# The k projection of the next head pair in the tail of the current one, in a two-layer RWKV and PEER backbone

**Trace summary.** How to read it: one execution, slowest core, us unless ns; L and a number is a source line. 1 busy time by engine, 2 the same in 40 slices (tenths; PEclk the granted TensorE clock), 3 DMA queues, 4 the chain that set the end, 5 groups by cost and what they waited for, 6 DMA issues and landing times. The chain is left out here.

```text
span 7249.4 us, 108340 instructions
## 1 busy us (share of the span) xinstructions
PE 5720.1 (79%) x43754; PEld 2831.8 (39%) x43754; DVE 3867.2 (53%) x9220; ACT 1142.5 (16%) x2805; POOL 2506.5 (35%) x2672
## 2 busy tenths in 40 slices
PE   6888888997757777777978888898966577777778
PEld 4676764454421111111246766654543211111112
DVE  4454547102698777754134545471048977777541
ACT  3242421001110000000032424210011100000000
POOL 0000000000257777777600000000004677777765
PEclk9999999998779999999998999999988899999999
DMA  2000010322889999999920000012127999999997
GB/s 90 15 22 15 22 29 21 122 87 78 286 310 406 409 409 409 407 405 409 386 81 17 19 15 21 23 28 67 50 76 286 337 409 409 409 409 407 406 387 308
DMA packets 672857, 1541.11 MB, mean 213 GB/s; under 512 B 57058, under 2 KB 318840, under 8 KB 672376
## 3 DMA queue, kind: packets, MB, share of 16 engines
q0 software_dynamic: 368640, 1342.34, 47.1%
q1 hardware_dynamic: 302960, 191.46, 8.9%
q10 hardware_dynamic: 776, 0.28, 0.0%
HBM read 1530.21 MB, written 3.67 MB: 212 GB/s over the span
## 5 line engine op out<-in xcount | busy, mean ns | idle before, releaser
L2000 PE MATMUL ps<-arena,w 128*32 128x512 f32 x5120 | 2273.8, 600 | 680.6 <-DMA arena<-peer_v,arena 671.1
L1887 DVE CUSTOM_DVE_ANT_0 arena<-arena,ps 128x1024 f32<-128x1024 f32 x1280 | 1536.9, 1221 | 796.0 <-DMA arena<-peer_u,arena 767.0
L1786 POOL DMA_INDIRECT arena<-peer_u,arena x1280 | 1220.1, 953 | 818.5 <-issue 317.4
L2000 PEld LDWEIGHTS ps<-arena,w 128*32 128x32 f32 x5120 | 457.5, 109 | 2473.9 <-DMA arena<-peer_v,arena 1641.9
L451 PE MATMUL ps<-h,w 128*128 128x512 f32 x4032 | 1172.5, 451 | 257.2 <-issue 137.2
L1798 POOL DMA_INDIRECT arena<-peer_v,arena x1280 | 1219.7, 953 | 432.1 <-issue 309.5
L451 PEld LDWEIGHTS ps<-h,w 128*128 128x128 f32 x4032 | 643.7, 198 | 786.1 <-issue 676.6
L607 PE MATMUL ps<-arena 64*64 64x64 f32 (+1 forms) x21376 | 765.2, 227 | 57.4 <-ACT arena L843 26.2
L607 PEld LDWEIGHTS ps<-arena 64*64 64x64 f32 x21376 | 738.0, 134 | 68.9 <-issue 39.1
L920 POOL COPY arena<-unit 128x640 f32<-128x640 f32 x32 | 23.1, 722 | 1855.5 <-POOLq L83 1854.5
L1948 ACT ACTIVATE arena<-arena 128x4 f32<-128x4 f32 x320 | 66.1, 207 | 2747.1 <-DVEq L1892 2747.1
(11 more groups left out here) (296 smaller groups left out, 4990.1 us busy)
## 6 DMA issues: line engine op xcount, KB each, us to landing
w<-w_in SPq DMA_DIRECT2D x132, 512.0 KB, 4.0
arena<-ada_w SPq DMA_DIRECT2D x24, 2048.0 KB, 10.8
w<-peer_wq SPq DMA_DIRECT2D x64, 512.0 KB, 10.0
arena<-peer_u,arena POOLq DMA_INDIRECT x1280, 15.7
arena<-peer_v,arena POOLq DMA_INDIRECT x1280, 15.7
w<-w_a_out SPq DMA_DIRECT2D x16, 512.0 KB, 4.0
w<-w_out SPq DMA_DIRECT2D x16, 512.0 KB, 4.2
w<-w_b_out SPq DMA_DIRECT2D x16, 256.0 KB, 2.7
```

The lines of the kernel that those rows point to most:

```text
L1786: eng.indirect_dma_start(ub[:, n % RING, :], None, ut, off).then_inc(u_in[n % RING], 16)
L1887: eng.tensor_tensor_reduce(ub[:, r, :], ub[:, r, :], token_rows[:, :], 1.0, 0.0, ALU.mult, ALU.add, hid[:, i:i + 1]).then_inc(u_free, 1)
L2000: mm = eng.matmul(sums[32 * j:32 * j + 32, c0:c0 + 512], wide[:, j, 32 * k:32 * k + 32], vb[:, r, c0:c0 + 512], start=(k == 0), stop=(k == ...
```

**Starting point.**

| what | value |
|---|---|
| median of 3 runs | 7256.28 us (7254.31 to 7260.08) |
| profiled execution | 7251.25 us, span 7249.4 us |
| PE, DVE, ACT, POOL busy | 79%, 53%, 16%, 35% |
| mean granted TensorE clock | 0.944 |
| one pass over a head pair (first parameter copy to the next pass's, mean of three passes) | 121.9 us |
| low-rank stage, layer 0: end of its last projection, end of its last activation | 100.7 us, 106.2 us |

**Computes.**

```python
def rwkv_mix(pa, s0, mu, w0, w2, a0, a2, g2, k_k, k_a, r_k, gn_g, gn_b):
    xa = pa + centred_shift(pa) * mu                  # pa = h @ w_in, columns r, k, v, w_lo, a_lo, g_lo
    r, k, v, w_lo, a_lo, g_lo = jnp.split(xa, [i1, i2, i3, i4, i5], axis=-1)
    w = -jax.nn.softplus(-(w0 + jnp.einsum('btdr,drc->btdc', jnp.tanh(w_lo), w2))) - 0.5
    decay = jnp.exp(-jnp.exp(w.astype(jnp.float32))).astype(dt)
    a = jax.nn.sigmoid(a0 + jnp.einsum('btdr,drc->btdc', a_lo, a2))
    g = jax.nn.sigmoid(g_lo) @ g2
    kk = (k * k_k) / norm(k * k_k)                    # per head
    k_dir = k * (1 + (a - 1) * k_a)
    ...
    s_fin, ys = lax.scan(step, s0.astype(dt), seqs)   # delta-rule state, both directions
    y = layernorm(ys[:, :, 0] + jnp.flip(ys[:, :, 1], axis=1), gn_g, gn_b, GN_EPS)
    return (y + bonus).reshape(Bn, T, A_WIDTH) * g, s_fin
```

**Patch.** The k projection leaves the head of a pass. It is made for the next pair in the tail of the current pass, in pieces of 1, 2, 2 and 3 blocks between the matmuls that are there, into `ps[1]`, which the head of the next pass reads. For the first pair it is made at the end of the low-rank stage. The k weights are thus loaded one pair further ahead. The products of the low-rank factors and the v projection take other PSUM tiles, and the final state is turned in `ps[0]`. The twelve one-column parameter copies of VectorE become four, of 3, 5, 1 and 3 columns, three of them strided.

```diff
     def wait_rwkv_weights(self, eng, l, hp, i):
-        eng.wait_ge(self.qkv_in[i], l * (16 * (KB + 1)) + (hp * 16 + 16))
+        loads = KB + 2 if i == 0 else KB + 1
+        eng.wait_ge(self.qkv_in[i], l * (16 * loads) + (hp * 16 + 16))
...
@@ stage_lowrank, SyncE and TensorE
+            eng.wait_ge(ahead, 1)
+            m.load_rwkv_weights(eng, l, 1, 0)
...
+            eng.wait_ge(padded, 4)
+            m.wait_rwkv_weights(eng, l, 0, 0)
+            project(eng, m, m.ps[1], 0, m.h).then_inc(ahead, 1)
@@ stage_rwkv, SyncE
-            for i in range(3):
-                eng.wait_ge(projected, i + 1)
+            for i in (1, 2):
+                eng.wait_ge(projected, i)
                 m.load_rwkv_weights(eng, l, hp + 1, i)
...
+            eng.wait_ge(ahead, 1)
+            m.load_rwkv_weights(eng, l, hp + 2, 0)
             eng.wait_ge(stored, 64)
@@ TensorE, head
-            m.wait_rwkv_weights(eng, l, hp, 0)
-            project(eng, m, m.ps[0], 0, m.h).then_inc(projected, 1)
             eng.wait_ge(small, 48)
-            za_product(eng, 0, 0, m.ps[3])
-            za_product(eng, 0, 1, m.ps[1])
-            za_product(eng, 1, 0, m.ps[2])
+            za_product(eng, 0, 0, m.ps[2])
+            za_product(eng, 0, 1, m.ps[0])
+            za_product(eng, 1, 0, m.ps[3])
             eng.wait_ge(sg, 1)
-            za_product(eng, 1, 1, m.ps[3])
+            za_product(eng, 1, 1, m.ps[2])
             m.wait_rwkv_weights(eng, l, hp, 1)
-            eng.wait_ge(sg, 2)
+            eng.wait_ge(padded, 3)
             project(eng, m, m.ps[1], 1, m.h).then_inc(projected, 1)
...
@@ TensorE, tail
             for e_ in range(2):
-                mm = per_head(eng, m.bank(2)[:, CH * e_:CH * e_ + CH], B.s_in[:, e_, :], m.unit[:, :])
+                mm = per_head(eng, m.ps[0][:, 768 + CH * e_:768 + CH * e_ + CH], B.s_in[:, e_, :], m.unit[:, :])
             mm.then_inc(f_turned, 1)
+            m.wait_rwkv_weights(eng, l, hp + 1, 0)
+            project(eng, m, m.ps[1], 0, m.h, range(0, 1))
             eng.wait_ge(y_out, 1)
             for c0, n in SEGMENTS:
+                if c0 > 0:
+                    eng.wait_ge(f_out, 1)
                 mm = eng.matmul(m.ps[0][:, c0:c0 + n], m.block[:, 6, :], ys[:, c0:c0 + n], start=True, stop=True)
             mm.then_inc(gsum, 1)
+            project(eng, m, m.ps[1], 0, m.h, range(1, 3))
             eng.wait_ge(gsq, 1)
             head_sums(eng, B.squares, gsum)
+            project(eng, m, m.ps[1], 0, m.h, range(3, 5))
             turn_wide(eng, 2)
+            project(eng, m, m.ps[1], 0, m.h, range(5, KB)).then_inc(ahead, 1)
@@ ScalarE
             def pad_in(i):
-                eng.wait_ge(projected, i + 1)
+                if i > 0:
+                    eng.wait_ge(projected, i)
                 eng.wait_ge(mixed, i + 1)
-                src = m.ps[i]
+                src = m.ps[(1, 1, 3)[i]]
@@ VectorE
-            for j, (i, r0) in enumerate(((0, R_MU), (0, R_MU + 8), (0, R_MU + 16), (0, R_W0), (0, R_W0 + 8), (0, R_A0),
-                                         (0, R_A0 + 8), (0, R_KK), (0, R_KA), (1, R_RK), (1, R_GNG), (1, R_GNB))):
-                j = j if j < 9 else j + 1
-                ch(eng.tensor_copy(par[:, j:j + 1], m.par[:, i, bass.ds(hp + r0, 1)]))
+            for j, i, r0, n in ((0, 0, R_MU, 3), (3, 0, R_W0, 5), (8, 0, R_KA, 1), (10, 1, R_RK, 3)):
+                src = m.par[:, i, bass.ds(hp + r0, 8 * n if n > 1 else 1)]
+                if n > 1:
+                    src = src.rearrange("p (a b) -> p a b", b=8)[:, :, 0]
+                ch(eng.tensor_copy(par[:, j:j + n], src))
```

More of the change, by code:

```diff
@@ L492, in stage_lowrank @@
     landed = [st.sem(f"w{i}") for i in range(3)]
-    projected, padded, mixed, dve = (st.sem(n) for n in ("projected", "padded", "mixed", "dve"))
+    projected, padded, mixed, dve, ahead = (st.sem(n) for n in ("projected", "padded", "mixed", "dve", "ahead"))
     m.used = 0
@@ L553, in stage_rwkv @@
     gsum, yc_ready, gsq, groot = s("y_summed"), s("y_centred"), s("y_squared"), s("gn_rooted")
-    q_ready, spread, widened = s("bonus_ready"), s("spread"), s("widened")
+    q_ready, spread, widened, ahead = s("bonus_ready"), s("spread"), s("widened"), s("ahead")
     B = mixing_buffers(m)
@@ L692, in _ @@
             eng.wait_ge(sg, 3)
-            project(eng, m, m.ps[2], 2, m.h, range(0, 4))
+            project(eng, m, m.ps[3], 2, m.h, range(0, 4))
             turn_wide(eng, 1)
-            project(eng, m, m.ps[2], 2, m.h, range(4, KB)).then_inc(projected, 1)
+            project(eng, m, m.ps[3], 2, m.h, range(4, KB)).then_inc(projected, 1)
             eng.wait_ge(sg, 4)
@@ L855, in _ @@
                     eng.wait_ge(za, 2 * e_ + i + 1)
-                    eng.activation((B.sig, B.rate)[i][e_], m.ps[((3, 1), (2, 3))[e_][i]][:, 0:T], ACT.Sigmoid,
+                    eng.activation((B.sig, B.rate)[i][e_], m.ps[((2, 0), (3, 2))[e_][i]][:, 0:T], ACT.Sigmoid,
                                    bias=par[:, 3 + 2 * i + e_:4 + 2 * i + e_]).then_inc(sg, 1)
@@ L908, in _ @@
             eng.wait_ge(f_turned, 1)
-            eng.activation(B.s_fin.rearrange("p e c -> p (e c)"), m.bank(2)[:, 0:P], ACT.Copy).then_inc(f_out, 1)
+            eng.activation(B.s_fin.rearrange("p e c -> p (e c)"), m.ps[0][:, 768:768 + P], ACT.Copy).then_inc(f_out, 1)
             eng.wait_ge(yc_ready, 1)
@@ L1126, in _ @@
             for i in range(3):
-                m.wait_rwkv_weights(eng, l, KB, i)
+                m.wait_rwkv_weights(eng, l, KB + 1 if i == 0 else KB, i)
             for n, b in enumerate(cols):
```

**Outcome.** Faster: a run takes 1.6% less time than it did.

The changed kernel takes 7140.17 us (median of 4 runs, 7137.23 to 7144.47) against 7257.76 us for the kernel before in the same comparison: ratio 0.984, 95% interval 0.9825 to 0.9854, 118 us less.

The account below looks back on a forecast made before the run. The prediction took the kernel as bound by each pass's own chain, sixteen passes with barriers: -7.7 us a pass, -123 in sixteen, plus 7 for the low-rank stage, gives -116, or 7140 us, range 7108 to 7180.

Parts of the forecast that it names:

- Head: Start of each pass: without the k projection there, the chain runs 9.5 us shorter, 10.1 saved less 0.6 given back.
- the sum of a pass: One pass of the loop over head pairs: -9.5 us at its start and +1.8 at its end, so -7.7 us.
- The first saving: Start of a pass: the copy-out no longer waits for the k projection, so the first sigmoid starts 10.1 us earlier.
- The give-back: Start of a pass: the low-rank products and the r projection take over TensorE's low clock, costing 0.6 us.
- Tail: End of each pass: the projection's blocks between the matmuls there cost 1.8 us, with 0.5 possibly gained in the transposes.
- one block unprotected: End of a pass: one block of the projection ahead of the sums over y delays them by 1.1 us.
- two against 1.74 us: End of a pass: two blocks set against the 1.74 us gap ahead of the head sums add 0.4 us.
- two against 1.28 us: End of a pass: two blocks set against the 1.28 us gap ahead of the transposes add 0.8 us.
- three behind the last transposes: End of a pass: the last three blocks of the projection hide under VectorE's closing operations.
- Low-rank stage: Before each layer's loop: the extra projection of 8.9 us, 5.5 of it in idle time, costs about 3.4 per layer.
- The way to a slower kernel: Low clock doubles 16 us of interleaved blocks and r projection, TensorE still late: +3 us a pass, about 7305; chance 0.03.

**Why the prediction was right, and where two sizes were off.**

**Main cause.** The k projection was the first link of the chain of a pass, and it stood at the place where TensorE starts late and on its low clock. With it gone from there, the low-rank products start 4.22 us into a pass instead of 15.07, and the r projection ends 9.0 us earlier. In the tail the same matmuls run in gaps and cost 1.6 us. The rest of the pass is nearly unchanged (9.0 us ahead at the end of the r projection, 9.2 at the copy of y), so 7.66 us a pass and 122.5 us in sixteen is what is left; the kernel went from 7257.76 to 7140.17 us. The parameter copies have no visible part in it. Made alone they gave a ratio of 1.0001 (0.9992 to 1.0011), and the changed kernel with its twelve copies put back stayed at 0.9846 (0.9829 to 0.9862) against 0.984. The other PSUM tiles were not tested alone; that nothing more than 0.2 us is gained behind the r projection speaks against a part of theirs.

**Head, forecast -9.5 us; measured -9.2 (k's norm applied, 37.49 to 28.30).** The forecast was right that the copy-out would then wait for the parameters and the products for the gate weights. Two of its sizes were off, and they nearly cancelled; that is luck. With the tail 0.2 us cheaper than forecast, the sum of a pass then met the forecast (-7.66 against -7.7).

- The first saving was put at 10.1 us by the fifth pass, in which the projection took 10.3 us; in that pass the first sigmoid did come 9.85 us earlier. The low-rank products moved forward by 10.85 on the mean, because the projection took longer in most passes: from TensorE's first matmul to the first low-rank product 11.75 us on the mean, against 10.2 in the fifth.
- The give-back, "0.6" for the low clock that the products and the r projection take over, measured 1.85 (10.85 at the start of the products, 9.0 at the end of the r projection). This is the term of the sum that was mis-sized most. Stretches of the fifth pass after: its start, the low-rank products, the r projection (columns: stretch, length, busy time of PE, PEld, DVE, ACT and POOL, granted clock, DMA share, GB/s):

```profile
569.54:573.93 4.39, 0.00 (x0) 0.00 (x0) 1.91 (x10) 2.57 (x4) 1.44 (x2) 0.69 0.50 142
573.93:580.79 6.86, 6.86 (x16) 3.85 (x16) 4.93 (x6) 3.71 (x5) 0.00 (x0) 0.50 0.04 10
580.79:591.69 10.90, 10.90 (x36) 5.96 (x35) 6.37 (x10) 10.53 (x13) 0.00 (x0) 0.81 0.01 2
```

The fifth pass of the kernel before: the k projection, then the same work from the first low-rank product on:

```profile
592.58:602.88 10.30, 10.30 (x33) 5.67 (x33) 0.66 (x7) 1.28 (x1) 0.00 (x0) 0.86 0.06 13
602.81:607.80 4.99, 3.81 (x17) 2.26 (x17) 3.18 (x4) 4.85 (x7) 0.00 (x0) 1.00 0.38 105
607.80:616.70 8.90, 8.90 (x36) 5.08 (x35) 6.33 (x9) 8.71 (x13) 0.00 (x0) 1.00 0.01 2
```

Before, the k projection met the low clock (0.86 over its 10.30 us) and what followed in this pass had 1.00, that is 2.4 GHz. After, TensorE idles through 4.39 us of the new pass, starts the products at 0.50 (1.2 GHz), and in this pass keeps that level into the r projection. The heads of two passes after, from their start to the head sums, show that the amount is not fixed:

```profile
569.54:591.53 21.99, 17.59 (x48) 9.65 (x49) 13.05 (x25) 16.77 (x21) 1.44 (x2) 0.69 0.12 32
684.63:703.78 19.15, 14.74 (x49) 8.50 (x50) 11.28 (x22) 14.76 (x20) 1.44 (x2) 0.82 0.14 39
```

Five of the sixteen heads are of the first kind (about 22 us at 0.69), nine of the second (18.4 to 19.3 us at about 0.82), and the first pass of each layer lies between (20.2 and 20.4 us at 0.75). What decides which of them a pass gets was not found.

One more size was off without a cost. The four parameter copies were put at 1.1 us and took 1.77, because two of them ended only behind GpSimd's copies (last section). The first sigmoid still waited for TensorE's first product (1.08 us in the fifth pass).

**Tail, forecast +1.8 us; measured +1.58.** The forecast laid the blocks against the idle time in front of the tail's own matmuls: one block unprotected, two against 1.74 us, two against 1.28 us, three behind the last transposes. Counted from the copy of y, the sums over y came 1.2 us later (forecast 1.1), the head sums 1.3 (1.5), the transposes 2.1 (2.3). In this tail the transposes themselves took 0.71 us instead of 1.33; from their start to VectorE's last copy 0.48 us were saved on the mean (0.5). By its own numbers the forecast should have put the two pairs of blocks (2.23 us each) at 0.49 and 0.95 us over the two stretches of idle time, not at 0.4 and 0.8; measured were 0.15 and 0.73, so the slip brought it nearer. The granted clock over the tail, from the copy of y to the last copy, before and after:

```profile
574.89:587.28 12.39, 5.50 (x31) 3.67 (x31) 5.94 (x9) 1.99 (x4) 0.00 (x0) 0.78 0.03 7
```
```profile
554.10:567.92 13.82, 13.21 (x63) 8.05 (x63) 5.93 (x9) 1.99 (x4) 0.00 (x0) 1.00 0.03 6
```

All sixteen tails after have 1.00; before they had 0.74 to 0.83. The Trainium skill (TensorE: Matmul & The Clock Gate, "What's actually happening") says that the throttled state is the default and that activity releases it. The traces agree: in the changed kernel 0.50 in the products that follow the idle start of a pass and 1.00 in a tail that is busy for 13.2 of 13.8 us, in the kernel before 0.78 in a tail that is busy for 5.5 of 12.4 us. With the pieces left out of the tail the kernel took 7119.09 us, so they cost 21 us in all, 1.3 a pass. By the traces it is 1.2: 1.7 us in the tail, of which the next head returned 0.5.

**The split into pieces.** With all eight blocks behind the last transposes the kernel took 7232.81 us, a ratio of 0.9969, although VectorE then ended a pass 1.1 us earlier (111.11 against 112.18). TensorE ran 6.0 us past it on the mean. So the gaps of the tail carry the gain as much as the move itself does.

**Low-rank stage, forecast +3.4 us a layer.** The first loop starts at 111.1 instead of 107.6 us: 3.5. The profiled spans differ by 112.6 us (7249.4 and 7136.8): 122.5 from the loops, less 3.5 in the first low-rank stage, 4.4 from the end of the first loop to the start of the second, and 2.0 after the second. Of these last 6.4 about 3.5 should be the second low-rank stage; the remaining 3 were not traced further. Two traces differ by as much where the code is the same: in the kernel before with only the parameter copies changed, the first loop starts 1.0 us later and the part after the second loop takes 3.6 us more.

**The way to a slower kernel** was a low clock in the interleaved blocks and the r projection, with a late TensorE at the head, put at +3 us a pass. That price does not follow from what it names: doubling 16 us adds 16, which less the 7.7 saved is about +8. In the tail the opposite came. In the head it came in part, most of all in the five heads of 22 us, and cost the mean of 1.85 us above.

**What to carry to other kernels.**

Look at what an engine does in the first microseconds of each pass of a loop: work that depends on nothing of that pass is best made at the end of the pass before, where the engine sits between short dependent steps. Lay the moved work out by the idle time in front of each of those steps; moved as one block it only shifts the barrier. And count the clock as part of the place: whatever is now first on an idle TensorE inherits the low level that the moved work used to absorb.

**What was not expected of the hardware.**

In the kernel before, TensorE made its first matmul 0.28 us after GpSimd's first copy in the first pass of each layer, but 3.5 to 4.2 us after it in the fourteen passes behind a jump back of the loop. VectorE started at 0.2 to 0.4 us in all of them. The trace names nothing that TensorE waited for ("issue"). Its DMA records have one thing that goes with it: in each of the fourteen passes a transfer of 16 KB on an instruction queue (q8) begins 0.9 to 1.5 us into the pass, and TensorE's first matmul follows its end by 1.6 to 1.8 us every time; a second such transfer begins 0.4 to 0.7 us after that matmul. The first pass of layer 0 has none there, and that of layer 1 has one while TensorE is already running. So TensorE may have waited for its instructions after the jump; no run tests this.

In the changed kernel the trace puts the start of the products down to the loads of the low-rank weights (3.2 to 4.8 us), and the delay no longer shows by itself. It shows in the gain. In the first pass of each layer the products moved forward by 7.3 and 7.5 us, in the others by 11.35 on the mean. The first pass of each layer fell by 3.9 and 3.7 us (117.25 to 113.34, 117.35 to 113.67), the twelve others that another pass follows by 8.1 on the mean (122.16 to 114.05). These are times from start to start. The 121.9 us in the table of the time before runs to the last parameter copy of the later pass; from first copy to first copy the same three passes take 120.8 us.

The four parameter copies took 1.77 us, 0.44 each, and the twelve single columns 3.41 us, 0.28 each. The four are not alike. In the fifth pass after, the first, of 3 columns, took 0.38 us, the one of 5 columns 0.64, the single column 0.15, and the last, again 3 strided columns, 0.17. What sets the two slow ones apart is GpSimd, which makes two copies at the start of the pass:

```profile
569.54 1.50 POOL L934 COPY arena<-unit 128x640 f32<-128x640 f32 x2 [112.05 <-POOLq L83]
```

The first of these ends 0.72 us into the pass and the second at 1.50. VectorE's first copy starts at 0.20 to 0.39 us and ends at 0.73 to 0.75 in all sixteen passes, its second ends at 1.52 to 1.53: each just behind a copy of GpSimd. A single column took 0.15 us in the same stretch in the kernel before. So in this kernel the two slow copies were held until GpSimd's copy was done. For 3 columns, width and stride alone cost 0.02 us (0.17 against 0.15); 5 columns without GpSimd beside them are not shown by any trace.
